# Local attention's values with both parts of V in one weight load

### What is the reference?

```python
def sink_attention(q, k, v, bias, sinks, valid=None):
    s = jnp.einsum('...qngd,...knd->...ngqk', q.astype(jnp.float32), k.astype(jnp.float32)) * (HEAD_DIM ** -0.5) + bias
    ...
    p = jax.nn.softmax(jnp.concatenate([s, sink], axis=-1), axis=-1)[..., :-1]
    o = jnp.einsum('...ngqk,...knd->...qngd', p, v.astype(jnp.float32))
    return o.astype(v.dtype)
```

### What was edited?

The weight load of a values matmul holds both parts of V, 64 columns each, so the product with the high part of V comes out in partitions 0 to 63 and that with the low part in partitions 64 to 127. Each block of keys takes two matmuls (high and low part of the probabilities) where it took three; the product of the two low parts is now included. ScalarE copies the lower half of the result to SBUF (`take_low`), VectorE adds it to the upper half and splits the sum, which is a buffer of its own, into high and low parts.

```diff
+        oa_f = work("oa_f", [P, 2, P], 78336)
+        va_low = work("va_low", [HD, 2, P], 79360)
...
+            def take_low(g):
+
+                w = width(SW_ORDER[g % 5])
+                act.wait_ge(swo_out, g + 1)
+                nc.scalar.activation(va_low[:, :, 0:w], att[HD:P, 3, 0:2 * P].rearrange("p (e n) -> p e n", e=2)[:, :, 0:w], ACT.Copy).then_inc(va_low_out, 1)
+
...
             for g in range(SW_TILES):
                 take_pT(g)
                 if g + 1 < SW_TILES:
                     normalise(g + 1)
                 ...
                 if g + 2 < SW_TILES:
                     exps(g + 2)
                 ended = sw_ended(SW_LEAD + 3 * g, 2)
                 if ended:
                     round_at(ended + 4)
+                take_low(g)
...
             def outputs(g):
                 pair, t = g // 5, SW_ORDER[g % 5]
                 w, c0 = width(t), t * P
-                dve.wait_ge(swo_out, g + 1)
+                own = oa_f[:, g % 2, 0:w]
+                dve.wait_ge(va_low_out, g + 1)
+                if g >= 2:
+                    dve.wait_ge(oa_split, g - 1)
                 for e in range(2):
-                    last = nc.vector.tensor_copy(oa_hi[e * HD:(e + 1) * HD, pair, c0:c0 + w], att[0:HD, 3, e * P:e * P + w])
-                last.then_inc(swo_hi, 1)
+                    last = nc.vector.tensor_tensor(oa_f[e * HD:(e + 1) * HD, g % 2, 0:w], att[0:HD, 3, e * P:e * P + w],
+                                                   va_low[:, e, 0:w], ALU.add)
+                last.then_inc(swo_taken, 1)
+                dve.wait_ge(swo_taken, g + 1)
+                nc.vector.tensor_copy(oa_hi[:, pair, c0:c0 + w], own).then_inc(swo_hi, 1)
                 dve.wait_ge(swo_hi, g + 1)
-                for e in range(2):
-                    cols = oa_hi[e * HD:(e + 1) * HD, pair, c0:c0 + w]
-                    last = nc.vector.tensor_tensor(oa_lo[e * HD:(e + 1) * HD, pair, c0:c0 + w],
-                                                   att[0:HD, 3, e * P:e * P + w], cols.bitcast(F32), ALU.subtract)
-                last.then_inc(swo_taken, 1)
+                nc.vector.tensor_tensor(oa_lo[:, pair, c0:c0 + w], own, oa_hi[:, pair, c0:c0 + w].bitcast(F32),
+                                        ALU.subtract).then_inc(oa_split, 1)
...
             def values(g):
-                terms = [(*block, *parts) for block in key_blocks(t) for parts in ((0, pT_hi), (0, pT_lo), (1, pT_hi))]
-                for m, (kb, vt, kn, v_part, p_part) in enumerate(terms):
-                    got = nc.tensor.matmul(att[0:HD, 3, 0:256].rearrange("p (e n) -> p e n", e=2)[:, :, 0:width(t)],
-                                           va_st[0:kn, vt, g // 10, v_part, :], p_part[0:kn, r, 2 * kb:2 * kb + 2, 0:width(t)],
+                terms = [(*block, part) for block in key_blocks(t) for part in (pT_hi, pT_lo)]
+                for m, (kb, vt, kn, part) in enumerate(terms):
+                    got = nc.tensor.matmul(att[:, 3, 0:256].rearrange("p (e n) -> p e n", e=2)[:, :, 0:width(t)],
+                                           va_st[0:kn, vt, g // 10, :, :].rearrange("p a n -> p (a n)"), part[0:kn, r, 2 * kb:2 * kb + 2, 0:width(t)],
                                            start=m == 0, stop=m == len(terms) - 1)
```

More of the change, by code:

```diff
@@ L193, in build @@
         p_ready, pT_out, pT_ready, swo_out, swo_hi, swo_taken = sem("p_ready"), sem("pT_out"), sem("pT_ready"), sem("swo_out"), sem("swo_hi"), sem("swo_taken")
+        va_low_out, oa_split = sem("va_low_out"), sem("oa_split")
         krows_out, vrows_out, vrows_ready, krows_ready = sem("krows_out"), sem("vrows_out"), sem("vrows_ready"), sem("krows_ready")
@@ L1585, in _ @@
                     pe.wait_ge(tile_taken, 2 * QKV)
+                    pe.wait_ge(oa_split, SW_TILES)
                     for n in range(3):
```

### What did one profiled run look like?

One profiled execution on the slowest core, in us unless ns is written; L12 is line 12 of the kernel. 1 busy time (PEld: TensorE's weight loads), 2 busy tenths in 40 slices (PEclk: granted clock), 3 DMA queues, 4 the chain that ended last, 5 costly groups with the idle time before them and its releaser, 6 DMA issues.

```text
span 899.4 us, 16141 instructions
## 1 busy us (share of the span) xinstructions
PE 847.2 (94%) x6197; PEld 824.0 (92%) x6197; DVE 636.5 (71%) x1075; ACT 381.4 (42%) x632; POOL 343.8 (38%) x248
## 2 busy tenths in 40 slices
PE   7988999999999797999999999999999999999894
PEld 4978999999898797999999999999999999999794
DVE  6467888425687868688434889479875889478885
ACT  5353666242457474764333333333332333233331
POOL 2451221322553737343443414643336424641320
PEclk9998999999999999999999999999999999999898
DMA  6751111523111111115222212332233212421102
GB/s 211 253 164 48 48 48 48 199 86 115 48 48 47 47 47 47 47 47 200 92 73 94 94 48 67 122 94 61 80 93 100 86 47 93 140 80 60 48 1 106
DMA packets 67391, 78.16 MB, mean 87 GB/s; under 512 B 2520, under 2 KB 62992, under 8 KB 66960
## 3 DMA queue, kind: packets, MB, share of 16 engines
q1 hardware_dynamic: 67200, 77.45, 26.7%
q10 hardware_dynamic: 144, 0.07, 0.0%
HBM read 70.15 MB, written 8.93 MB: 88 GB/s over the span
## 4 chain that ended last, share of the span: by engine, by line
PE 79%; DVE 13%; ACT 4%; issue 2%; DMA 1%; ACTq 0%; DVEq 0%
PE pan L1355 51%; PE pan L1533 12%; PE att L1533 10%; DVE sp L1048 1%; DVE sp_lo L1054 1%; PE att L1397 1%; PE att L1472 1%; DVE sp_hi L1052 1%; PE att L1445 1%; PE att L1462 1%; DVE sp L1043 1%; DVE ob_lo L1104 1%; DMA x_rows<-in_x_prompt 1%; DVE S_f L1201 1%; DVE w_lo L1217 1%
## 5 line engine op out<-in xcount | busy, mean ns | idle before, releaser
L430 POOL TENSOR_TENSOR w_lo<-raw,w_hi 128x512 fp32r<-128x512 f32 x164 | 225.0, 1395 | 361.1 <-ACT w_hi L492 161.0
L1355 PE MATMUL pan<-a_hi,w_hi 128*128 128x288 f32 x672 | 148.8, 303 | 0.0
L1355 PE MATMUL pan<-a_lo,w_hi 128*128 128x288 f32 x672 | 146.6, 300 | 0.0
L1355 PE MATMUL pan<-a_hi,w_lo 128*128 128x288 f32 x672 | 146.2, 300 | 0.0
L1355 PEld LDWEIGHTS pan<-a_hi,w_hi 128*128 128x128 f32 x672 | 110.5, 194 | 1.6 <-POOL w_lo L430 1.3
L1355 PEld LDWEIGHTS pan<-a_lo,w_hi 128*128 128x128 f32 x672 | 110.8, 193 | 0.0
L1355 PEld LDWEIGHTS pan<-a_hi,w_lo 128*128 128x128 f32 x672 | 110.7, 193 | 0.0
L1355 PE MATMUL pan<-h_hi,w_hi 128*128 128x288 f32 x512 | 109.9, 296 | 0.0
L1355 PE MATMUL pan<-h_hi,w_lo 128*128 128x288 f32 x512 | 109.7, 295 | 0.0
L1355 PE MATMUL pan<-h_lo,w_hi 128*128 128x288 f32 x512 | 109.6, 295 | 0.0
L1533 PE MATMUL pan<-F_hi,w_hi 128*128 128x288 f32 x320 | 96.6, 302 | 3.7 <-DVE xT L1240 3.7
(11 more groups left out here) (243 smaller groups left out, 1772.3 us busy)
## 6 DMA issues: line engine op xcount, KB each, us to landing
raw<-in_w_in SPq DMA_DIRECT2D x34, 512.0 KB, 4.7
raw<-in_w_up SPq DMA_DIRECT2D x32, 512.0 KB, 4.7
raw<-in_w_down SPq DMA_DIRECT2D x32, 512.0 KB, 5.0
raw<-in_w_out SPq DMA_DIRECT2D x8, 512.0 KB, 4.0
x_spill<-xT SPq DMA_DIRECT2D x1, 2304.0 KB, 10.8
xT<-x_spill SPq DMA_DIRECT2D x1, 2304.0 KB, 10.9
x_rows<-in_x_prompt SPq DMA_DIRECT2D x2, 1024.0 KB, 6.7
raw<-in_w_pa SPq DMA_DIRECT2D x4, 512.0 KB, 4.0
```

What stands on the lines that cost most here:

```text
L430: last = nc.gpsimd.tensor_tensor(w_lo[:, slot, k:k + 4, :], raw[:, rs, k:k + 4, j * P:(j + 1) * P], w_hi[:, slot, k:k + 4, :].bitcast(F32) ...
L1355: got = nc.tensor.matmul(out[:, h, 0:HALF], w, x[:, h * HALF:(h + 1) * HALF], start=first and n == 0, stop=last and n == 2)
```

### How fast was the old version?

| what | before |
|---|---|
| median of 3 runs | 899.21 us |
| the profiled execution, its own time | 901.46 us |
| its span in the profile | 899.4 us |
| PE (TensorE matmul) busy | 847.2 us, 94% |
| DVE (VectorE) busy | 636.5 us, 71% |
| ACT (ScalarE) busy | 381.4 us, 42% |
| POOL (GpSimd) busy | 343.8 us, 38% |
| PE busy from 80 to 165 us, around the local attention | 80.61 of 85.00 us |
| DVE, ACT, POOL busy in it | 68.26, 53.87, 17.73 us |

### Did it help?

Slower: a run takes 2.6% more time than it did.

| | before | after |
|---|---|---|
| median, us | 900.66 (4 runs, 897.76 to 902.55) | 923.55 (4 runs, 921.17 to 925.53) |
| ratio, 95% interval | | 1.0256 (1.0213 to 1.0298) |
| span of the profiled execution, us | 899.4 | 922.9 |
| first to last `pT_lo` matmul of the values, us | 86.2 to 162.7 | 85.7 to 185.4 |

The change makes the kernel 22.9 us slower. The two spans differ by 23.5 us, the stretches from the first to the last values matmul by 99.7 - 76.5 = 23.2 us: nearly the whole loss arises in the twenty tiles of the local attention.

A forecast was written before the change was run, and what follows sets the result against it. Serial turns of VectorE and ScalarE were to bound local attention: about 10 us for full tiles, perhaps 3 for smaller, a few for weight panels, reaching the end nearly whole. Forecast 916 us, range 907 to 926.

The forecast's parts named there:

- The saving on TensorE: Local attention values: four matmuls for six save about 0.24 us in each of 12 full tiles, some 4 us in all.
- The ring: Local attention: scores, exponentials, copy, outputs, denominators, low part, next scores run serially; 4.8 us a full tile, 4.9 with semaphores.
- The weight panels: In five of twenty local attention rounds a weight panel's rounding stands between exponentials and copy: a few us more.
- The regular rounds: Local attention: full tiles 0.85 us over TensorE's round, about 10 us over 12 tiles; smaller tiles perhaps 3 more.
- The strongest way to the other side: Engines run ahead, copy and additions hide beneath projection matmuls, 4 us come off: about 895 us; faster by over 0.5%: 0.04.

### Why was the prediction right?

**The main cause.** VectorE's outputs of a tile were made to wait for a copy on ScalarE that stands behind the exponentials of the tile two ahead, and those need scores that VectorE computes just before the outputs. Two engines that had worked side by side now took turns, and the kernel went from 900.66 to 923.55 us. With the old matmuls and the wait alone (on a copy of two columns, 0.15 us) the kernel took 916.76 us against 901.77; with the whole change, and only the copy moved ahead of the exponentials (and of the panel rounding behind them), it took 903.16 us, not to be told from the kernel before (ratio 1.0002, 0.9982 to 1.0021).

**The saving on TensorE** was put at about 0.24 us in a full tile and 4 us in all. The matmuls do run as foreseen: in the changed kernel, where TensorE wasn't waiting, four of them passed in 0.47 us where six took 0.71 to 0.77. But TensorE's time was not the stage's time. With the wide matmuls alone the tiles came every 3.96 us instead of 4.03, over the stage 1.2 us, and the kernel took 897.35 us (0.994 to 0.9985 of before). In the change the saving became waiting time, as predicted.

**The ring** was put at 4.8 us for a full tile, 4.9 with semaphores. Clean pieces from the chain of the changed kernel add up to the same: copy 0.41 with the step to VectorE, additions 0.62, rounding 0.26, subtraction 0.29, denominators 0.28, low part 0.59 to 0.66, scores 1.11, exponentials 1.21, together 4.8. No turn made of full tiles alone was clean: the four of them took 5.89, 5.89, 7.61 and 5.71 us, and 4.76 each without the additional pieces named below. The copy was put at 0.368 us and took 0.382; rounding and subtraction were put at 0.45 together and took 0.53.

**The sizes were off in both directions.** The weight panels were put at "a few us more" in five of the twenty rounds, which was too little. In each of those rounds the chain holds the rounding itself (0.95 us) and then, as the rounding sets GpSimd off on the low part of that panel, a rounding of the outputs of 0.39 to 0.41 us instead of 0.24 and a subtraction of 1.25 instead of 0.29: 2.1 us a round, 10.4 in all. The regular rounds were put at 10 us more for the full tiles and 3 for the smaller ones, which was too much: only one round in five consists of full tiles alone. The others, where they held nothing else, took 4.50 to 4.57 us, or 4.15 and 4.16 where the outputs were those of the sample tokens. Against 4.03 us a tile before, the regular rounds come to about 8 us more, an estimate from these turns and from the rest less the pieces named here. The chain also holds pieces that the forecast did not name: two outputs of the projection (`qkvT`), and three small operations that took 1.21 to 1.25 us instead of 0.17 while GpSimd worked. Pieces of the chain of the changed kernel, the first two a clean turn:

```profile
97.56 0.39 ACT va_low L597
...
102.13 0.39 ACT va_low L597
...
104.56 0.72 DVE qkvT L891
...
105.93 1.21 DVE snk L964
...
145.69 0.72 DVE qkvT L891
...
147.14 1.25 DVE negm L961
...
148.41 1.22 DVE snk L964
```

They add 4.6 us, and 8 + 10.4 + 4.6 makes 23, near the 23.2 us by which the stage grew; this sum is read from one trace and not tested term by term. The forecast was 16.8 us more (916 against 899.2), and 22.9 were measured: the time lay inside the range, near its upper end. That it came this close owes something to luck, as regular rounds put too dear made up in part for held instructions that were left out.

**The strongest way to the other side**, that copy and additions hide beneath the projection's matmuls and the kernel ends near 895 us, needed engines that run ahead. VectorE waited for the copy in all twenty tiles, 32.3 us in sum. With the copy ahead of the exponentials the work does mostly hide, yet no gain is shown: 903.16 us against 901.77.

**What stays open.** The wait on a copy of two columns, alone, gave 15.0 of the 22.9 us. The longer copy accounts for about 4 of the rest (an estimate: 16 x 0.23 + 4 x 0.12 us, by the two copies' durations); that the held subtractions make up what remains was read from the trace and not tested by itself. In the changed kernel and in the one with the wait alone the panel's rounding stands between exponentials and copy, and the moved copy passes both at once, so their shares are told apart by the chain alone. Nor was it settled how much of the wide matmuls' 0.4% comes from the matmuls, since in the profiled execution the stage also began 2.8 us earlier.

### What carries over to other kernels?

Before a step is handed to another engine, write down what stands ahead of it in that engine's list and what that in turn waits for: if the answer comes back to the engine that gave the work away, the two take turns, however short the step is. A saving on the busiest engine is worth only what the next ring leaves: some 4 us of matmuls came out as 1.2 over the stage here, even without the ring. When such a step can't be avoided, its place in the other engine's list is the first thing to try; one moved line was worth some 20 us here.

### What did the runs show of the hardware?

**GpSimd holds VectorE's instructions on SBUF.** While GpSimd did its two subtractions of a weight panel, VectorE's subtraction with both inputs in SBUF took 1.25 us from 119.28; without GpSimd the same form took 0.29. GpSimd's row of the changed kernel's timeline:

```profile
117.87 2.51 POOL L433 TENSOR_TENSOR w_lo<-raw,w_hi 128x512 fp32r<-128x512 f32 x2 [9.51 <-ACT w_hi L502]
```

 The additions of the same turn, with one input in PSUM, took their usual 0.28 and 0.29 in spite of it. The former subtraction read PSUM and never took more than 0.285 us. In the kernel before it was other operations on SBUF that were held, `negm` and `snk` of 128x2 (up to 1.2 us against 0.17). The Trainium skill (SBUF — State Buffer, Who interferes with whom) says that a VectorE instruction with two SBUF inputs contends with a GpSimd instruction that reads SBUF, and that the later one is blocked; the trace agrees, with 1.25 against 0.29 us.

**TensorE's clock falls behind some of the pauses that the ring makes.** In the changed kernel TensorE stood idle for 1.87 of the 4 us from 118 on; these are its windows of time (start:end, us, PE busy and count, granted clock, DMA share, GB/s):

```profile
118.00:122.00 4.00, 2.13 (x16) 1.00 0.07 7
122.00:126.20 4.20, 4.20 (x23) 0.59 0.75 243
126.20:130.00 3.80, 3.80 (x33) 1.00 0.00 0
```

Just behind the pause the granted clock averaged 0.59, a mixture of the levels 1.2 and 2.4 GHz, and 23 matmuls filled 4.20 us where 33 filled the 3.80 us after them. Not every pause did this: TensorE was idle for 1.97 of the 4 us from 134 on, and the granted clock stayed at 1.00. The DMA traffic of the slow stretch is not needed for it: from 112 to 116 us the clock averaged 0.57 without any, and in the kernel before it stayed at 1.00 from 118 to 120 us at a DMA share of 1.09. Mostly TensorE stood off the chain of waits then, so no cost shows there. Twice it came onto the chain, the first time in these pieces of the chain of the changed kernel (granted clock 0.57 from 153 to 157 us):

```profile
153.36 1.15 PE att L1485 x4
154.51 1.44 PE pan L1368 x6
155.95 0.87 PE att L1475 x4
...
185.25 0.47 PE att L1485 x4
```

Four values matmuls took 1.15 us there and 0.47 at the end of the stage, at full clock; the second time, from 180.12 us, they took 0.74. Six projection matmuls took 1.44 us there against 0.80 in the kernel before. The Trainium skill (TensorE: Matmul & The Clock Gate, What's actually happening) states these two levels; 1.15 against 0.47 us is somewhat more than their ratio of two. How much of the 22.9 us this is was not tested.
